# Three unused tiles of 32 bytes that shift where the matmul operands begin in SBUF

**Trace summary.** How to read it: one execution, slowest core, us unless ns; L and a number is a source line. 1 busy time by engine, 2 the same in 40 slices (tenths; PEclk the granted TensorE clock), 3 DMA queues, 4 the chain that set the end, 5 groups by cost and what they waited for, 6 DMA issues and landing times.

```text
span 2335.8 us, 39244 instructions
## 1 busy us (share of the span) xinstructions
PE 2217.5 (95%) x15820; PEld 1941.8 (83%) x15820; DVE 1500.1 (64%) x2399; ACT 928.4 (40%) x1448; POOL 42.1 (2%) x37
## 2 busy tenths in 40 slices
PE   6999889999989989999999989999999999899998
PEld 2655568888768689999998988799989999688997
DVE  4789664444455766676667784576686676656666
ACT  3224532222234744453344452443353343344343
POOL 0000000000003000000001000000000000000000
PEclk8999899999999999999999998999999999999999
DMA  7768222222222045555554311345545553133553
GB/s 283 263 245 311 85 74 97 95 95 91 90 90 82 16 166 182 184 168 181 185 181 150 121 47 56 109 162 185 184 145 187 182 172 127 64 135 128 184 183 117
DMA packets 93555, 338.87 MB, mean 145 GB/s; under 512 B 10224, under 2 KB 12400, under 8 KB 93168
## 3 DMA queue, kind: packets, MB, share of 16 engines
q1 hardware_dynamic: 92096, 331.84, 42.0%
q10 hardware_dynamic: 1328, 5.21, 0.6%
HBM read 335.96 MB, written 1.05 MB: 144 GB/s over the span
## 4 chain that ended last, share of the span: by engine, by line
PE 87%; DVE 7%; ACT 3%; DMA 2%; issue 1%; SPq 0%; DVEq 0%; ACTq 0%
PE ps L550 22%; PE ps L552 21%; PE ps L551 21%; PE ps L952 2%; PE ps L655 2%; DMA ring<-weights 2%; PE ps L562 2%; PE ps L563 1%; PE ps L1221 1%; PE ps L573 1%; DVE WS L2045 1%; PE ps L725 1%; PE ps L900 1%; PE ps L1032 1%; DVE RS L2448 1%
## 5 line engine op out<-in xcount | busy, mean ns | idle before, releaser
L2045 DVE TENSOR_TENSOR WS<-ring,WS 128x1024 fp32r<-128x1024 f32 x484 | 594.7, 1231 | 382.3 <-ACT WS L1501 380.7
L1501 ACT CAST WS<-ring 128x1024 fp32r<-128x1024 f32 x484 | 504.3, 1044 | 597.4 <-PE ps L552 509.7
L550 PE MATMUL ps<-HS,WS 128*128 128x256 f32 x1968 | 559.8, 284 | 2.5 <-DVE WS L2045 2.5
L552 PE MATMUL ps<-HS,WS 128*128 128x256 f32 x1968 | 556.8, 283 | 0.0
L551 PE MATMUL ps<-HS,WS 128*128 128x256 f32 x1928 | 545.6, 283 | 0.0
L550 PEld LDWEIGHTS ps<-HS,WS 128*128 128x128 f32 x1968 | 377.6, 192 | 4.8 <-DVE WS L2045 3.8
L552 PEld LDWEIGHTS ps<-HS,WS 128*128 128x128 f32 x1968 | 377.6, 192 | 0.0
L551 PEld LDWEIGHTS ps<-HS,WS 128*128 128x128 f32 x1928 | 370.1, 192 | 1.0 <-issue 1.0
L550 PE MATMUL ps<-HTS,WS 128*128 128x256 f32 x960 | 272.3, 284 | 2.4 <-DVE HTS L2125 1.6
L551 PE MATMUL ps<-HTS,WS 128*128 128x256 f32 x960 | 271.6, 283 | 0.0
L552 PE MATMUL ps<-HTS,WS 128*128 128x256 f32 x960 | 271.6, 283 | 0.0
(11 more groups left out here) (422 smaller groups left out, 3147.6 us busy)
## 6 DMA issues: line engine op xcount, KB each, us to landing
ring<-weights SPq DMA_DIRECT2D x630, 512.0 KB, 3.4
X<-xs ACTq DMA_DIRECT2D x1, 2048.0 KB, 8.6
con<-const ACTq DMA_DIRECT2D x1, 2016.0 KB, 9.9
X<-mem ACTq DMA_DIRECT2D x1, 1024.0 KB, 5.5
y<-X SPq DMA_DIRECT2D x4, 256.0 KB, 2.2
vecs<-vec SPq DMA_DIRECT2D x1, 311.5 KB, 7.2
con<-const SPq DMA_DIRECT2D x1, 130.0 KB, 8.4
```

Source lines behind the costliest of these rows:

```text
L550: pe.matmul(dst, w[0][:, cut], upper, start=first, stop=False, skip_group_check=True)
L552: return pe.matmul(dst, w[1][:, cut], upper, start=False, stop=last, skip_group_check=True)
L1501: act.copy(WS[:, split % HALVES, 0, :], ring[:, panel % RING, :]).then_inc(uppers_ready, 1)
L2045: dve.tensor_tensor(WS[:, split % HALVES, 1, :], ring[:, panel % RING, :], WS[:, split % HALVES, 0, :].bitcast(F32), ALU.subtract).then_in ...
```

**Old kernel.**

| | before |
|---|---|
| time, median of 3 runs (us) | 2336.57 (2321.16 to 2337.48) |
| span of the profiled execution (us) | 2335.8 |
| TensorE matmul busy, share of the span | 95% |
| TensorE on the chain that ended last | 87% |
| VectorE, ScalarE busy | 64%, 40% |
| matmuls of L550 to L552, HS or HTS moving, 256 columns | 8,744 |
| matmuls of L550 to L552, CH or HID moving, 512 columns | 1,968 |
| L824, WS moving, CH stationary, 256 columns, mean ns | 279 (L823: 280, L822: 305) |
| TensorE waiting for WS before L550 (us in all) | about 4 |

**Reference program.**

```python
def sq_relu_mlp(h, w1, w2):
    return jnp.square(jax.nn.relu(h @ w1)) @ w2

def swiglu(x, w_gate, w_up, w_down):
    return (jax.nn.silu(x @ w_gate) * (x @ w_up)) @ w_down
...
    for l in range(DEPTH):
        ng = norm_g[l]
        h = swiglu(rms_norm_2(x, ng[0]), ffn_w_gate[l, 0], ffn_w_up[l, 0], ffn_w_down[l, 0])
        x = x + 0.5 * rms_norm_2(h, ng[1])
        h = rms_norm_2(x, ng[2])
...
        x = x + rms_norm_2(h, ng[5])
        h = swiglu(rms_norm_2(x, ng[6]), ffn_w_gate[l, 1], ffn_w_up[l, 1], ffn_w_down[l, 1])
        x = x + 0.5 * rms_norm_2(h, ng[7])
```

**Change tried.** Three tiles of 8 floats a partition (32 bytes) are declared and never used. The allocator puts one tile behind the other and rounds each start up to 32 bytes. Where the tiles begin, modulo 64 bytes:

| tile | before | after |
|---|---|---|
| ring | 0 | 0 |
| WS | 0 | 32 |
| MKV, HS2, HTS, con | 0 | 0 |
| vecs | 32 | 32 |
| X, H, RS, MOD, GS, small, HID, CH, arena, HG | 32 | 0 |

```diff
         ring = sb("ring", RING, D)
 
+        sb("ws_pad", 8)
         WS = sb("WS", HALVES, 2, D, dt=F32R)
+        sb("hs_pad", 8)
         with ExitStack() as memory:
             MKV = memory.enter_context(nc.sbuf_tensor("MKV", [P, KT, T], F32))
         HS2 = sb("HS2", 2, KT, T, dt=F32R)
         HTS = sb("HTS", 2, 2, T, dt=F32R)
         con = sb("con", CON_N)
         vecs = sb("vecs", VEC_N)
+        sb("x_pad", 8)
         X = sb("X", KT, 2 * T)
         H = sb("H", KT, 2 * T)
         RS = sb("RS", 2, 2 * T)
```

**Predicted.** The prediction took TensorE, busy for 95% of the span, to bound the kernel. Its terms, 16 + 13 - 1.5, about 27 us off 2336.6, gave 2309 us, range 2294 to 2328.

**After the run.** New time over old: 0.9898, so faster.

| | before | after |
|---|---|---|
| median (us) | 2336.64 (2321.16 to 2338.89) | 2308.82 (2303.90 to 2312.78) |
| ratio to before, 95% interval | | 0.9898 (0.9874 to 0.9922) |
| span of the profiled execution (us) | 2335.8 | 2307.9 |
| mean granted clock of TensorE | 0.977 | 0.980 |

A forecast was written before the change was run, and what follows sets the result against it.

The forecast's parts named there:

- TensorE sets the time of these loops: Whole kernel: TensorE, busy for 95% of the span, bounds it, so a matmul's cost goes straight into the time.
- the 256-column product gets cheaper when its two operands lie unlike to each other: HS and HTS against WS: unlike phases help, not one operand being off; 8,744 matmuls, about 16 us.
- that term: HS and HTS moving 256 columns against WS: 8,744 matmuls save 1.8 ns each, about 16 us.
- The second term: 512-column CH and HID products, L550 to L552 and some 340 others: 5.5 ns less each, about 13 us.
- The third term: fp32 products of arena or H with ring or con, some 700, become alike and give back 1 to 2 us.

**Why the time was right and its terms were not.**

Two tiles are called alike here when both begin on a multiple of 64 bytes or both 32 bytes off one, and unlike when only one is off. A step is the time from one matmul's start to the next, steady where it is at full clock and without a wait.

The main cause: the kernel has some 8,900 steady steps in which HS or HTS moves 256 columns through TensorE against a 128 x 128 block of WS. With both tiles beginning on a multiple of 64 bytes a new product started every 120.08 ns; with WS 32 bytes off, every 116.98 ns. That is 27.5 us of the 28 us by which the profiled span fell (2335.8 to 2307.9).

- That TensorE sets the time of these loops, and that what a product saves goes straight into the total, held: matmul busy time fell by 29 us (2217.5 to 2188.5) and the span by 28, with busy share unchanged at 95%.
- That the 256-column product gets cheaper when its two operands lie unlike to each other, and not because one of them has moved, held. With a tile in front of WS alone, WS and HS both ended up 32 bytes off, the step was 120.05 ns again and the kernel took 2337 us. With WS left in place and HS and HTS moved 32 off it was 116.80 ns.
- The size of that term was too small: 1.8 ns a product, 16 us, was forecast, and 3.1 ns, 27 us, was measured. The 1.8 came from 22 steps of a short stage (CH against WS at 256 columns, 118.2 ns), and that stage itself fell to 2.57 us over 22 steps, 116.8 ns, with the change. The stage was another case than the one it stood for: counted modulo 128 bytes, its moving tile began 96 beyond the stationary one, and the change puts HS and HTS 32 beyond WS. Over all steady steps of CH against WS at 256 columns the distance of 96 has 118.3 ns, before and again with a tile in front of WS alone, and 32, in the changed kernel, has 116.7; HS and HTS at 32 have 116.8 to 117.0 in three kernels. Why 96 costs more than 32 is open.
- The second term failed: 512-column products of CH and HID were to gain 5.5 ns each, 13 us, because their moving tile would come onto a multiple of 64. They went from 233.30 to 233.32 ns. The comparison behind it (CH against WS 395 ns, WS against HS 390 ns) was sound, but it was read as "the moving tile is off", where the two groups also differed in being unlike or like. The change keeps CH and WS unlike, only with the roles exchanged. With CH and WS alike, on the multiple or both off it, the step of CH and HID against WS was 227.0 ns, in three kernels. In the changed kernel WS moving against HS became unlike and rose from 227.5 to 233.2 ns (47 steps without a wait), which is the same rule.
- The third term, 1 to 2 us lost in the fp32 products that become alike, was not there. The largest such group, the arena against the ring at 256 columns, went from unlike to alike and kept its 380 ns, and X against the ring kept its step (215.9 ns, then 215.8, over 111 steps). No fp32 product read here reacted; the rule is shown for fp32r operands alone.

```profile
L952 PE MATMUL ps<-arena,ring 128*128 128x256 f32 x256 | 55.9, 380 | 1.2 <-DVE arena L2374 1.2
...
L955 PE MATMUL ps<-arena,ring 128*128 128x256 f32 x256 | 55.9, 380 | 1.2 <-DVE arena L2377 1.2
```

So the total was hit at 2309 against 2308.8 by luck: a term that was 11 us too small and a loss of 1 to 2 us that did not come made up for one that was 13 us too large. The change left the 512-column gain unused: with the tile in front of X dropped the kernel took 2293 us.

Why the rule turns round between 256 and 512 columns is open; no run has another width. The steps are a clue, no more. TensorE's full clock is 2.4 GHz, at which 256 columns last 106.7 ns and 512 last 213.3, so that the overhead is 13.4 ns (alike) or 10.3 (unlike) at 256, and 13.7 or 20.0 at 512. The Trainium skill, "TensorE: Matmul & The Clock Gate", section "Back-to-back issue gap", puts the gap of an isolated matmul at full clock at 262 and 518 cycles for these widths, 109 and 216 ns. This case's traces have 117 to 120 and 227 to 233 in fp32r with a weight load for each product, above it in every layout, so the measured steps decide here.

**What to carry to other kernels.**

Where TensorE is the bound and its starts repeat at a fixed step above the columns' own time, and the operands are fp32r, look at where the moving and the stationary tile begin modulo 64 bytes, relative to each other: unlike for 256 columns (120.1 to 117.0 ns) and alike for 512 (233.3 to 227.0 ns) were worth 2.6% and 2.7% of those products in this kernel, and a tile of 32 bytes sets it. At 256 columns note the distance modulo 128 as well: a moving tile 32 beyond the stationary one had 116.7 to 117.3 ns, one 96 beyond 118.3. Compare steps from start to start, over hundreds of matmuls, and before crediting a difference between two groups to one operand, write down the position of both operands in both groups. A change of one pad moves every tile behind it, so list all operand pairs whose likeness flips.

**What the runs showed of the hardware.**

The place of a tile changes the cost of a matmul, though all these places are allowed. The Trainium skill, "SBUF — State Buffer", section "Operand start alignment", says that an operand may start at any multiple of its element size, and that this rule is about legality and not speed. In this case every layout ran, and the speed of a product at one width differed by 2.6 to 2.7% between them.

In the stretches read at half clock the effect is absent. In these, TensorE had waited 4.37 us for ScalarE and ran HS against WS at a granted clock of 0.50, which is 1.2 GHz; the window's row (us, busy and count of each engine, then the granted clock), the product after the wait, and two starts 11 apart in the kernel before:

```profile
839.00:844.00 5.00, 4.79 (x22) 4.82 (x23) 5.00 (x14) 2.96 (x9) 0.00 (x0) 0.50 0.01 3
```

```profile
839.22 0.55 PE L562 MATMUL ps<-HS,WS 128*128 128x256 f32 x1 [4.37 <-ACT HS L1519]
839.56 0.41 PE L563 MATMUL ps<-HS,WS 128*128 128x256 f32 x1
...
841.91 0.41 PE L562 MATMUL ps<-HS,WS 128*128 128x256 f32 x1
```

and in the kernel after, two starts 15 apart:

```profile
837.00:842.00 5.00, 5.00 (x24) 5.00 (x25) 4.96 (x13) 2.51 (x8) 0.00 (x0) 0.50 0.00 0
```

```profile
837.76 0.41 PE L565 MATMUL ps<-HS,WS 128*128 128x256 f32 x1
...
840.96 0.41 PE L566 MATMUL ps<-HS,WS 128*128 128x256 f32 x1
```

2.35 / 11 = 213.6 and 3.20 / 15 = 213.3 ns: alike or not, a product costs its 256 columns at 1.2 GHz and nothing more. At full clock a 256-column product costs 10 to 13 ns more than its columns. The weight loads show no simple cause: those of HS against WS took 192 ns alike and 188 unlike, as the steps would have it, but those of CH and HID against WS, mostly for 512-column products, took 188 ns in either case, while the step of those products moved by 6 ns. Which part of reading the two operands costs the time, no run here shows.
